# Attention: the division by the sums of the probabilities moved from each unit's probabilities to each finished pair of heads

### What is the reference?

```python
# windowed attention of the even mixer (the sink joins the sum)
o = jnp.einsum('bnhgqk,bnkhd->bnqhgd', (p / denom).astype(v.dtype), vw)

# grouped and latent attention of the second block, twice each
sc = jnp.einsum('bqhgd,bkhd->bhgqk', qblk, k).astype(jnp.float32) * scale
p = jax.nn.softmax(sc, axis=-1).astype(v.dtype)
return jnp.einsum('bhgqk,bkhd->bqhgd', p, v)
...
merged = g_a * (ya @ w_branch_a) + g_b * (yb @ w_branch_b)
return merged @ w_o
```

### Which lines change?

The probabilities stay unscaled. VectorE writes the inverse sums of a pair's four units into a small tile; SyncE stores that tile as two rows of 512 in DRAM, waits, and reads each row back into 64 partitions. VectorE multiplies the pair's output out of PSUM with these rows into a raw tile, ScalarE rounds the raw tile, and GpSimd subtracts for the low part (VectorE for the last pair of a phase). The wait that lets TensorE use an output bank again is now for the multiplication.

```diff
@@ -204,6 +204,9 @@
         red = sb("red", [P, 4, 12])
         tok = sb("tok", [P, 4, 6])
         sb("fill", [P, 48])
+        inverse = sb("inverse", [P, 2, 2, 4])
+        norm_a = sb("norm_a", [P, S])
+        inverse_rows = nc.dram_tensor("inverse_rows", (2, 2, S), F32, kind="Internal").ap()
         sqsum = sb("sqsum", [P, S])
         tmp = sb("tmp", [P, 2, S])
         g_lo, = over("work", ("g_lo", [P, CONV_T, S], F32R))
...
...
@@ -298,7 +305,8 @@
         tables_loaded, odd_loaded = sem("tables_loaded"), sem("odd_loaded")
         pooled, pool_rounded, pool_split = sem("pooled"), sem("pool_rounded"), sem("pool_split")
         scores_ready, rowmax_ready, probs_ready = sem("scores_ready"), sem("rowmax_ready"), sem("probs_ready")
-        sums_inverted, probs_scaled = sem("sums_inverted"), sem("probs_scaled")
+        sums_inverted, head_normed = sem("sums_inverted"), sem("head_normed")
+        inverse_stored, inverse_spread = ([sem(f"{n}{i}") for i in range(2)] for n in ("inverse_stored", "inverse_spread"))
         turned_a, turned_b, copied_a, copied_b = sem("turned_a"), sem("turned_b"), sem("copied_a"), sem("copied_b")
         attended, head_rounded, head_split = sem("attended"), sem("head_rounded"), sem("head_split")
         a_ready, glu_done, xbc_done, z_done = sem("a_ready"), sem("glu_done"), sem("xbc_done"), sem("z_done")
@@ -1277,7 +1285,7 @@
                         mm.then_inc(scores_ready, 1)
                 if 0 <= s - BEHIND < n:
                     u, g = units[s - BEHIND], c.units + s - BEHIND
-                    pe.wait_ge(probs_scaled, g + 1)
+                    pe.wait_ge(probs_ready, g + 1)
                     if u["rows"]:
                         if g:
                             pe.wait_ge(copied_a, g)
@@ -1315,7 +1323,7 @@
                     pe.wait_ge(copied_b, g + 1)
                     hd = c.heads + u["head"]
                     if u["n"] == 0 and hd >= 2:
-                        pe.wait_ge(head_split, hd - 1)
+                        pe.wait_ge(head_normed, hd - 1)
                     if s - BEHIND - 1 in ready:
                         pe.wait_ge(*ready[s - BEHIND - 1])
                     many = u["keys"] // P
@@ -1342,8 +1350,6 @@
                     u, g = units[s], c.units + s
                     r = red[:, g % 4, :]
                     dve.wait_ge(scores_ready, g + 1)
-                    if g >= 4:
-                        dve.wait_ge(probs_scaled, g - 3)
                     ch.link(dve.reduce_max(r[:, 0:2], scores[g % 2][:, :, 0:u["keys"]], mybir.AxisListType.X))
                     if u["nsink"] is not None:
                         ch.link(dve.scalar_tensor_tensor(out=r[:, 2:4], in0=r[:, 0:2], scalar=-u["scale"], in1=u["nsink"],
@@ -1360,7 +1366,10 @@
                     dve.wait_ge(probs_ready, g + 1)
                     if u["nsink"] is not None:
                         ch.link(dve.tensor_tensor(r[:, 4:6], r[:, 4:6], r[:, 6:8], ALU.add))
-                    dve.reciprocal(r[:, 8:10], r[:, 4:6]).then_inc(sums_inverted, 1)
+                    hd = c.heads + u["head"]
+                    if u["n"] == 0 and hd >= 2:
+                        dve.wait_ge(inverse_stored[hd % 2], 16 * (hd // 2))
+                    dve.reciprocal(inverse[:, hd % 2, :, u["n"]], r[:, 4:6]).then_inc(sums_inverted, 1)
                 if 0 <= s - BEHIND < n:
                     u, g = units[s - BEHIND], c.units + s - BEHIND
                     dve.wait_ge(turned_b, g + 1)
@@ -1370,13 +1379,17 @@
                 e = s - BEHIND - 2
                 if 0 <= e < n and units[e]["n"] == 3:
                     u, hd = units[e], c.heads + units[e]["head"]
-                    dve.wait_ge(head_rounded, hd + 1)
-                    dve.tensor_tensor(u["lo"], bank[HEADS[hd % 2]][:], u["hi"].bitcast(F32), ALU.subtract)\
-                       .then_inc(head_split, 1)
+                    dve.wait_ge(attended, c.units + e + 1)
+                    dve.wait_ge(inverse_spread[hd % 2], 32 * (hd // 2 + 1))
+                    dve.tensor_tensor(u["raw"], bank[HEADS[hd % 2]][:], u["norm"], ALU.mult).then_inc(head_normed, 1)
+                    if e == n - 1:
+                        dve.wait_ge(head_split, hd)
+                        dve.wait_ge(head_rounded, hd + 1)
+                        dve.tensor_tensor(u["lo"], u["raw"], u["hi"].bitcast(F32), ALU.subtract).then_inc(head_split, 1)
 
         def attend_act(act, c, units, turned, extra=()):
             n = len(units)
-            for s in range(n + BEHIND + 2):
+            for s in range(n + BEHIND + 3):
                 if 0 <= s - BEHIND < n:
                     u, g = units[s - BEHIND], c.units + s - BEHIND
                     act.wait_ge(turned_a, g + 1)
@@ -1399,22 +1412,43 @@
                     ins.then_inc(probs_ready, 1)
                 if s in extra:
                     extra[s]()
-                e = s - BEHIND - 1
+                e = s - BEHIND - 2
                 if 0 <= e < n and units[e]["n"] == 3:
-                    u, g, hd = units[e], c.units + e, c.heads + units[e]["head"]
-                    act.wait_ge(attended, g + 1)
-                    act.activation(u["hi"], bank[HEADS[hd % 2]][:], ACT.Copy).then_inc(head_rounded, 1)
+                    u, hd = units[e], c.heads + units[e]["head"]
+                    act.wait_ge(head_normed, hd + 1)
+                    act.activation(u["hi"], u["raw"], ACT.Copy).then_inc(head_rounded, 1)
 
         def attend_pool(pool, c, units, extra=()):
 
-            for s, u in enumerate(units):
-                g = c.units + s
+            for s in range(len(units) + BEHIND + 1):
                 if s in extra:
                     extra[s]()
-                pool.wait_ge(sums_inverted, g + 1)
-                p = pbuf[:, g % 4, :, 0:u["keys"]]
-                pool.tensor_tensor(p, p, red[:, g % 4, 8:10].unsqueeze(2).broadcast_to([P, 2, u["keys"]]), ALU.mult)\
-                    .then_inc(probs_scaled, 1)
+                e = s - BEHIND - 2
+                if 0 <= e < len(units) - 1 and units[e]["n"] == 3:
+                    u, hd = units[e], c.heads + units[e]["head"]
+                    pool.wait_ge(head_rounded, hd + 1)
+                    pool.tensor_tensor(u["lo"], u["raw"], u["hi"].bitcast(F32), ALU.subtract).then_inc(head_split, 1)
+
+        def attend_sp(sp, c, units):
+
+            for s, u in enumerate(units):
+                if u["n"] != 3:
+                    continue
+                hd = c.heads + u["head"]
+                h, nth = hd % 2, hd // 2 + 1
+                sp.wait_ge(sums_inverted, c.units + s + 1)
+                if nth > 1:
+                    sp.wait_ge(inverse_spread[h], 32 * (nth - 1))
+                sp.dma_start(inverse_rows[h].rearrange("s (n q) -> q s n", q=P), inverse[:, h], allow_slow_non_contiguous=True)\
+                  .then_inc(inverse_stored[h], 16)
+                sp.wait_ge(inverse_stored[h], 16 * nth)
+                if hd:
+                    sp.wait_ge(head_normed, hd - u["apart"])
+                if u["ropes"]:
+                    sp.wait_ge(rope_split, len(ROPES) * (c.at("tables") + 1))
+                for side in range(2):
+                    sp.dma_start(u["norm"][side * HD:(side + 1) * HD, :], inverse_rows[h, side:side + 1, :].to_broadcast([HD, S]))\
+                      .then_inc(inverse_spread[h], 16)
 
         def attend_end(c, units):
             c.units += len(units)
@@ -1437,7 +1471,8 @@
                         keys=(hi - lo + 1) * P, scale=HD ** -0.5, col=None, n=n, nsink=e_nsink[:, j, :],
                         masks=[((m - lo) * P, mask) for m, mask in ((n - 1, 0), (n + 1, 1)) if lo <= m <= hi],
                         v=[[e_v[:, keys, m * P + half.start:m * P + half.stop] for m in range(lo, hi + 1)] for half in halves],
-                        hi=m_hi[:, 2 + j, :], lo=m_lo[:, 2 + j, :]))
+                        ropes=0, norm=norm_a[:], apart=0,
+                        hi=m_hi[:, 2 + j, :], lo=m_lo[:, 2 + j, :], raw=m_raw[:, 2 + j, :]))
             return units
 
         even_turned = [tmp, e_u[:, :, 0:S]]
@@ -1454,6 +1489,8 @@
             for j in range(20):
                 if j == RING - 1:
                     tables()
+                if j == 12 + RING:
+                    attend_sp(sp, c, even_units())
                 load(sp, c.blocks + j, t["ev_in"][j] if j < 12 else t["ev_out"][j - 12])
                 i = j - RING
                 if 2 <= i < 10:
@@ -2238,7 +2275,7 @@
                          opens=True, closes=True, joint=None, head=j, rows=True,
                          keys=S, col=8 * j + 2 * n, n=n, nsink=None, masks=[],
                          v=[[b_va[:, m * P + half.start:m * P + half.stop] for m in range(4)] for half in halves],
-                         hi=ya_hi[:, j, :], lo=ya_lo[:, j, :])
+                         ropes=0, norm=norm_a[:], apart=0, hi=ya_hi[:, j, :], lo=ya_lo[:, j, :], raw=ya_raw[:, j, :])
```

(15 more changed lines are left out.)

### Where does the old version spend its time?

The page is one execution under the profiler, slowest core; times in us unless marked ns, Lnnn a source line. Parts: engine busy times, 40 slices in busy tenths (PEclk is TensorE's granted clock), DMA queues, the critical chain, the costliest instruction groups (busy, mean ns, idle before and its releaser), DMA issues.

```text
span 3389.6 us, 47920 instructions
## 1 busy us (share of the span) xinstructions
PE 3334.5 (98%) x18368; PEld 2740.6 (81%) x18368; DVE 2094.2 (62%) x2991; ACT 1541.7 (45%) x2418; POOL 2007.8 (59%) x2336
## 2 busy tenths in 40 slices
PE   9999999999999999999999999999999999999999
PEld 8888868888888888758888886788788877888887
DVE  5556776644764477876645678326766685238667
ACT  4334554333533355575333547434444566334444
POOL 6555655555655557754665558555655676546664
PEclk9999999999999999999999999999999999999999
DMA  5223303233232412202332220123222210332321
GB/s 175 81 86 120 104 26 120 80 112 112 81 106 87 136 61 94 84 2 85 125 112 100 81 87 23 61 90 125 100 100 87 92 60 14 98 114 88 111 100 62
DMA packets 89267, 303.42 MB, mean 90 GB/s; under 512 B 10448, under 2 KB 15056, under 8 KB 88656
## 3 DMA queue, kind: packets, MB, share of 16 engines
q1 hardware_dynamic: 86928, 298.27, 26.0%
q10 hardware_dynamic: 2112, 2.10, 0.2%
HBM read 296.13 MB, written 2.10 MB: 88 GB/s over the span
## 4 chain that ended last, share of the span: by engine, by line
PE 44%; DVE 10%; issue 2%; POOL 1%; ACT 1%; DMA 0%; DVEq 0%; ACTq 0%; POOLq 0%
PE bank L426 8%; PE bank L427 8%; PE bank L428 8%; PE bank L983 3%; PE bank L985 3%; PE bank L984 3%; PE bank L1324 1%; DVE red L1347 1%; PE scores L1270 1%; PE bank L2437 1%; PE bank L1289 1%; PE bank L2438 1%; PE bank L2439 1%; POOL extra_lo L415 1%; DVE sqsum L584 1%
## 5 line engine op out<-in xcount | busy, mean ns | idle before, releaser
L415 POOL TENSOR_TENSOR w_lo<-w_raw,w_hi 128x256 fp32r<-128x256 f32 x1754 | 1380.2, 822 | 1048.8 <-ACT w_hi L388 798.4
L426 PE MATMUL bank<-xh,w_hi 128*128 128x512 f32 x2544 | 994.2, 391 | 4.1 <-issue 1.5
L428 PE MATMUL bank<-xh,w_lo 128*128 128x512 f32 x2544 | 988.6, 389 | 0.0
L427 PE MATMUL bank<-xl,w_hi 128*128 128x512 f32 x2544 | 988.4, 389 | 0.0
L388 ACT ACTIVATE w_hi<-w_raw 128x1024 fp32r<-128x1024 f32 (+2 forms) x485 | 498.9, 1039 | 672.4 <-DMA w_raw<-in_ffn_up 272.1
L426 PEld LDWEIGHTS bank<-xh,w_hi 128*128 128x128 f32 x2544 | 477.8, 188 | 103.8 <-issue 3.2
L428 PEld LDWEIGHTS bank<-xh,w_lo 128*128 128x128 f32 x2544 | 477.6, 188 | 99.8
L427 PEld LDWEIGHTS bank<-xl,w_hi 128*128 128x128 f32 x2544 | 477.9, 188 | 96.7 <-issue 0.5
L1106 DVE TENSOR_TENSOR y_tok<-y_tok,bank 128x512 f32<-128x512 f32 x232 | 157.5, 685 | 224.0 <-PE bank L985 224.0
L415 POOL TENSOR_TENSOR extra_lo<-extra_raw,w_hi 128x256 fp32r<-128x256 f32 x208 | 187.1, 932 | 138.9 <-ACT w_hi L388 119.4
L1140 DVE TENSOR_TENSOR work<-bank,sqsum 128x512 f32<-128x512 f32 x88 | 60.7, 690 | 268.1 <-PE bank L428 268.1
(11 more groups left out here) (460 smaller groups left out, 6170.9 us busy)
## 6 DMA issues: line engine op xcount, KB each, us to landing
w_raw<-in_ffn_up SPq DMA_DIRECT2D x176, 512.0 KB, 3.5
w_raw<-in_b_ffn_up SPq DMA_DIRECT2D x64, 512.0 KB, 3.6
extra_raw<-in_ffn_down SPq DMA_DIRECT2D x52, 512.0 KB, 4.5
w_raw<-in_b_gates SPq DMA_DIRECT2D x48, 512.0 KB, 3.5
extra_raw<-in_b_ffn_down SPq DMA_DIRECT2D x40, 512.0 KB, 4.6
w_raw<-in_od_in SPq DMA_DIRECT2D x33, 512.0 KB, 3.6
w_raw<-in_b_in SPq DMA_DIRECT2D x24, 512.0 KB, 3.8
w_raw<-in_ffn_down SPq DMA_DIRECT2D x20, 512.0 KB, 3.5
```

The costliest lines, as they stand in the source:

```text
L415: ins = pool.tensor_tensor(lo_of(g, part), raw_of(g, part), hi_of(g, part).bitcast(F32), ALU.subtract)
L426: pe.matmul(out, wh, hi, start=first, stop=False)
L427: pe.matmul(out, wh, lo, start=False, stop=False)
L428: return pe.matmul(out, wl, hi, start=False, stop=last)
```

### How fast was the old version?

| | |
|---|---|
| time of the profiled execution | 3391.45 us |
| its span | 3389.6 us |
| TensorE busy | 3334.5 us, 98% of the span |
| GpSimd busy | 2007.8 us, 59% |
| VectorE busy | 2094.2 us, 62% |
| ScalarE busy | 1541.7 us, 45% |
| scaling of the probabilities (L1416) | 88 times, 151.3 us on GpSimd; 1895 ns for 128x1024 |
| row maxima of the even mixer (L1347) | 24, first start at 430.6, last at 488.5 us |
| row maxima of the first later mixer (L1347) | 32, first start at 2044.3, last at 2137.3 us |
| hardware DMA queue q1 | 26.0% of 16 engines |

### What did the forecast say?

TensorE was taken to set the time, nearly full inside attention too, with VectorE's loop the next bound after GpSimd. Savings of 2 to 3 us in each of two mixers and 0.5 us in the even one, about 5 us, gave 3386 us (3377 to 3402).

### Faster or slower?

Slower: a run takes 3.6% more time than it did.

The changed kernel takes 3511.70 us, the median of 5 runs (3509.3 to 3517.52), against 3391.56 us before: a ratio of 1.0359, 95% interval 1.0344 to 1.0374, so 3.6% slower. The forecast was 3386 us, between 3377 and 3402 us.

What follows compares the result with a forecast made beforehand.

Steps and rivals of the forecast that it cites:

- GpSimd's scaling is mostly hidden: In attention, GpSimd's 1.9 us multiplication per wide unit is mostly hidden; it holds 5.4% of a 70 us chain of waits.
- the 5 us counted as saved: Over the three attentions: 2 to 3 us saved in each of two mixers and 0.5 us in the even one.
- a run of 6.2 us in the chain of waits of one mixer: Scaling and the latent-query split behind it, from 2111.16 to 2117.38 us; 2 to 3 us of it counted as saved.
- VectorE does one multiplication in place of one subtraction of the same shape, so nothing: On VectorE, per pair of heads: one multiplication replaces a subtraction of the same shape, adding nothing.
- The store takes two to three times the 2.6 us of a 64 KB transfer: Per pair's exchange: storing 1,024 single numbers takes two to three times 2.6 us, reads 3 to 4 us; just hidden.
- slacks of 10 and 12 us: Time for store and two reads to land: four steps, about 12 us in wide units, 10 us in even ones.
- its four steps: Store and reads of a pair must land within four unit steps, 3.0 us each in wide units, 2.5 us in even.
- The last pair lies under the gate projection: At the end of attention, the last pair's added step is hidden under the gate projection; no cost counted.
- The strongest way to the other side: Store over 10 us, VectorE stalls 2 to 4 us in most pairs, about 3425 us; slower by over 0.2% given 0.21.

### Why was the prediction wrong?

The main cause: the store of the inverse sums, written as 1,024 single numbers of 4 bytes, took 8.7 to 11.4 us, and VectorE, which works in program order, stood 86.9 us waiting for it and for the reads behind it. With the same 4 KB written as 128 runs of 32 bytes (in another order, so the output is scaled by the wrong sums), and all else equal, the kernel took 3414.7 us in place of 3511.7 us: 97 of the 120 us. A second cause, which nobody had looked at, is where tiles lie: the new tile of 64 bytes per partition shifts everything declared behind it, and with a filler tile 64 bytes larger in the kernel before, and nothing else, the time was 3411.5 us, 19 us more. With the fast store and the 64 bytes taken out of a filler tile the time was 3394.4 us, 1.0006 of before (0.9997 to 1.0016). The two causes are the whole loss.

Step by step:

- *GpSimd's scaling is mostly hidden, because TensorE asks for a unit three steps later.* Hidden it was, but the 5 us counted as saved were not there: this term of the sum was mis-sized. It came from a run of 6.2 us in the chain of waits of one mixer. With the scaling gone and neither cause present, the kernel was not faster (3394.4 us against 3392.3 us; the interval allows a gain of 1 us at most), and the units came no faster (95.6 us from the first to the last row maximum of the first later mixer, against 93.0 us). That the scaling was worth nothing is one reading; that a small gain was eaten by the added steps isn't excluded. TensorE was busy 17.9 to 18.5 of 20 us with GpSimd at 5.0 to 6.7, where before it was busy 18.0 to 18.5 with GpSimd at 15.9 to 19.7. The chain shows who ended each wait last, not how far behind the next one was.
- *VectorE does one multiplication in place of one subtraction of the same shape, so nothing.* Right: the multiplication takes 680 to 692 ns at the median, the subtraction took 680 to 686 ns.
- *The store takes two to three times the 2.6 us of a 64 KB transfer, and the reads 3 to 4 us, so 8 to 12 us together and just hidden.* This is the step that failed. The reads were sized well (median 3.7 us), the store was not: 8.7 to 11.4 us, 3.3 to 4.4 times the 2.6 us, so 12.4 to 15.1 us with the reads against slacks of 10 and 12 us. The estimate scaled the 64 KB transfer, where what cost was the cut into single numbers: the same 4 KB in 128 pieces took 1.4 to 2.6 us, and packets under 512 B rose by 1,072 per pair. The Trainium skill, page "DMA: Bandwidth & Descriptors", section "Rules for kernel authors", says that a strided or non-contiguous last dimension becomes one descriptor per element and should be rearranged; the packets counted here agree.
- *Only the latency of one pair was weighed against its four steps.* Missing was that SyncE works the pairs off one by one: 13.1 us for the first pair, where the even mixer made one in 10 us, so the next pair's store waits behind it. Missing too was the reuse of the buffer: in the latent half two pairs finish one after the other, their two stores take 20.5 us, and the reciprocals of the next two pairs wait for them. That wait was 26.5 us over the kernel, and four buffers in place of two made the kernel 20.4 us faster with the store as slow as ever.
- *The last pair lies under the gate projection.* Only in part with this store: the last two pairs' stores and reads ran from 2208.4 to 2234.7 us, the gate projection's two blocks from 2212.4 to 2225.5 us, and TensorE was idle for 4.3 of the 12 us from 2224 to 2236 us.
- *The strongest way to the other side: the store takes over 10 us, VectorE stalls 2 to 4 us in most pairs, about 3425 us.* The mechanism was the one that came. Its price of some 35 us was low by its own terms (2 to 4 us in most of 22 pairs is up to 88 us), and it was 97 us in fact: VectorE waited 86.9 us, 4 us per pair on average, for the exchange, TensorE in the profiled runs was idle for 70.1 us more than with the fast store, and its same work took 28.5 us longer, as it came back from stalls at the lower level of its clock (mean granted clock 0.985 against 0.998; sixteen turns 1.12 us at a granted clock of 0.50 in place of 0.71 us).
- *No step looked at addresses.* The 19 us of the shift alone would have carried the time past the range (3411.5 us against an upper end of 3402 us).

The matmuls that became slower have an operand behind the new tile (the down projections' by 6 ns on average, 19.7 us over 3,192); the 7,584 matmuls on `xh` and `xl`, declared ahead of it, took 2957.6 us before and 2957.8 us with the shift. Open: what it is about an offset of 64 bytes that costs time, as 2,048 bytes more cost none and a few groups behind the tile stayed as they were; why taking the 64 bytes out beside the slow store gained 29.6 us, 10 us more than the shift costs alone, so that the slow store costs 88 us without the shift and 97 us with it; and whether any order of the store that keeps the right sums in the rows is fast, which wasn't tried.

### What carries over to other kernels?

Price a transfer by its pieces, not its bytes, and then weigh not only its latency against the slack of one user but the whole round, store, wait and reads on one queue, against the rate at which rounds come, and every buffer that the slow transfer keeps busy. Relieving an engine that is at 98% in a stretch is worth nothing if the next bound stands right behind it: before counting a piece of the chain as saved, look for the wait that would end second. A new small tile ahead of large ones can change the time of every instruction that uses them: compare the mean ns of untouched groups before and after, and place small tiles where they move nothing.

### What did the runs show of the hardware?

- The same 4 KB from 128 partitions to DRAM: 8.7 to 11.4 us as 1,024 pieces of 4 bytes; as 128 pieces of 32 bytes SyncE could issue the dependent reads 1.4 to 2.6 us after it had issued the store.
- All tiles behind a filler 64 bytes higher in each partition: the down projections' matmuls of 128x512 went from 389 to 398 ns at the median in their first pass (393 to 398 on average in the largest group), those with both operands ahead of the filler stayed, and the kernel took 19.1 us more. With 2,048 bytes in place of 64, beside the fast store, the matmuls were at 389 ns and the kernel took 3394.4 us against 3392.3 us. In this kernel the addresses are worth 0.57%, more than the change was meant to bring.
